# The rows of an expert beyond 128: from a turned form with split weights to plain float32 products in four column groups

**Profile.** One profiled execution on the slowest core, in us unless ns is written; L12 is line 12 of the kernel. 1 busy time (PEld: TensorE's weight loads), 2 busy tenths in 40 slices (PEclk: granted clock), 3 DMA queues, 4 the chain that ended last, 5 costly groups with the idle time before them and its releaser, 6 DMA issues.

```text
span 2035.6 us, 34387 instructions
## 1 busy us (share of the span) xinstructions
PE 1990.2 (98%) x12290; PEld 1758.1 (86%) x12291; DVE 1564.0 (77%) x1944; ACT 1105.8 (54%) x1273; POOL 116.9 (6%) x104
## 2 busy tenths in 40 slices
PE   7999999999999999999999999999999999999998
PEld 6879877777778788999999988888999888999876
DVE  6866535343457594888888899999888898888998
ACT  6532433333345423555655577777655777655776
POOL 0000000000000000300000010100100100000250
PEclk9999999999999999999999999999999999999999
DMA  5312623232322123977787799999877899877993
GB/s 199 104 63 94 261 90 96 89 98 88 101 80 88 63 73 106 263 271 259 239 284 254 247 330 390 350 385 363 284 265 263 284 391 355 276 265 248 320 396 157
DMA packets 218751, 449.50 MB, mean 221 GB/s; under 512 B 13264, under 2 KB 64480, under 8 KB 218704
## 3 DMA queue, kind: packets, MB, share of 16 engines
q1 hardware_dynamic: 210560, 421.05, 59.3%
q0 software_dynamic: 8144, 27.82, 3.6%
HBM read 431.87 MB, written 16.96 MB: 220 GB/s over the span
## 4 chain that ended last, share of the span: by engine, by line
PE 86%; DVE 8%; issue 2%; ACT 1%; DMA 1%; DVEq 0%; SPq 0%; ACTq 0%; POOLq 0%
PE ps L617 17%; PE ps L619 17%; PE ps L618 17%; PE ps L959 15%; PE ps L976 8%; PE ps L961 6%; PE ps L978 3%; PE ps L686 1%; DVE w_lo L1837 1%; DVE w_lo L1840 1%; DMA raw<-in_moe_w_dram 1%; DVE w_lo L1400 1%; DVE ex L1421 0%; PE ps L641 0%; PE ps L880 0%
## 5 line engine op out<-in xcount | busy, mean ns | idle before, releaser
L959 PE MATMUL ps<-xt,w_hi 128*128 128x304 f32 x1792 | 451.2, 342 | 0.4 <-issue 0.4
L1837 DVE TENSOR_TENSOR w_lo<-raw,w_hi 128x1024 fp32r<-128x1024 f32 x336 | 408.9, 1217 | 53.3 <-ACT w_hi L1250 50.2
L1250 ACT ACTIVATE w_hi<-raw 128x1024 fp32r<-128x1024 f32 x340 | 357.7, 1052 | 119.7 <-PE ps L961 70.3
L961 PE MATMUL ps<-xt,w_lo 128*128 128x152 f32 x1792 | 418.1, 233 | 0.0
L1840 DVE TENSOR_TENSOR w_lo<-raw,w_hi 128x1024 fp32r<-128x1024 f32 x336 | 408.5, 1216 | 0.0
L1252 ACT ACTIVATE w_hi<-raw 128x1024 fp32r<-128x1024 f32 x340 | 357.0, 1050 | 3.5 <-DMA raw<-in_moe_w_dram 3.3
L961 PEld LDWEIGHTS ps<-xt,w_lo 128*128 128x128 f32 x1792 | 342.6, 191 | 0.1
L959 PEld LDWEIGHTS ps<-xt,w_hi 128*128 128x128 f32 x1792 | 336.9, 188 | 0.7 <-issue 0.6
L617 PE MATMUL ps<-act_hi,w_hi 128*128 128x512 f32 x608 | 243.2, 400 | 5.0 <-DVE act_lo L1441 5.0
L619 PE MATMUL ps<-act_hi,w_lo 128*128 128x512 f32 x608 | 241.0, 396 | 0.0
L618 PE MATMUL ps<-act_lo,w_hi 128*128 128x512 f32 x608 | 240.9, 396 | 0.0
(11 more groups left out here) (351 smaller groups left out, 3216.9 us busy)
## 6 DMA issues: line engine op xcount, KB each, us to landing
raw<-in_moe_w_dram SPq DMA_DIRECT2D x672, 512.0 KB, 5.5
raw<-in_w_in_dram SPq DMA_DIRECT2D x19, 1024.0 KB, 5.2
raw<-in_ffn_w_gate_dram SPq DMA_DIRECT2D x11, 1024.0 KB, 5.4
raw<-in_ffn_w_up_dram SPq DMA_DIRECT2D x11, 1024.0 KB, 5.4
raw<-in_ffn_w_down_dram SPq DMA_DIRECT2D x11, 1024.0 KB, 4.9
raw<-in_w_out_dram SPq DMA_DIRECT2D x8, 1024.0 KB, 5.0
y_rows<-mult POOLq DMA_DIRECT2D x1, 8192.0 KB, 28.8
y_rows<-yacc POOLq DMA_DIRECT2D x7, 512.0 KB, 5.2
```

What stands on the lines that cost most here:

```text
L959: pe.matmul(pairs_of(ps[:, bank, 0:2 * NW]), hi_[:, k % 4, f * P:(f + 1) * P], xt[:, k, :, 0:NW], start=k == 0, stop=False)
L961: last = pe.matmul(ps[:, bank, NW:2 * NW], lo_[:, k % 4, f * P:(f + 1) * P], xt[:, k, 0, 0:NW], start=False, stop=k == KT - 1)
L1250: act.activation(slot_hi[p % 6][:, 0:half], raw6(p)[:, 0:half], ACT.Copy).then_inc(w_hi_half, 1)
L1837: dve.tensor_tensor(slot_lo[p % 6][:, 0:half], raw6(p)[:, 0:half], f32(slot_hi[p % 6][:, 0:half]), ALU.subtract)
```

**Timings so far.**

- median of 3 runs: 2038.23 us (2035.92 to 2040.43)
- the profiled execution: 2037.31 us, its span 2035.6 us
- first matmul of the first item, last of the last: at 825.9 and 2016.6 us of the span
- TensorE (PE) busy: 98% of the span
- VectorE (DVE), ScalarE (ACT) busy: 77%, 54%
- DRAM read: 431.87 MB

**Reference program.**

```python
top_logit, top_e = lax.top_k(logits, TOP_K)          # TOP_K = 2 of N_EXPERTS = 8
gates = jax.nn.softmax(top_logit, axis=-1)
...
def expert_block(args):
    xb, e = args
    return (jax.nn.silu(xb @ w1[e]) * (xb @ w3[e])) @ w2[e]
...
y = jax.ops.segment_sum(y_rows.astype(F32) * row_gate[:, None], row_tok, num_segments=n + 1)[:n]
```

**Change tried.** The limit goes from 152 to 160 rows (`NW = P + 32`), and the turned form is dropped. Every item is now the plain one for its first 128 rows. If it has more, the up to 32 tail rows are done beside that as plain float32 products, the 32 tail rows being the stationary columns; the 512 columns of a chunk (or the 1024 of the output) are cut into four, and each quarter's result goes to its own 32 partitions of PSUM. They read the weights as loaded, not the split parts, so that a raw buffer must now be kept until they are through (`raw_used`, which SP waits for).

```diff
-NW = P + 24
+NW = P + 32
...
+HELD = MOE0
...
                         sp.wait_ge(w_lo_done, at_ + (MOE0 - 5))
+                        sp.nop(nofuse=True)
+                        sp.wait_ge(raw_used, at_ + (HELD - 5))
...
+            def open_tail_rows():
+
+                pe.matmul(ps[:, 7, 0:2], idt[0:HD, :], idt[0:HD, HD:HD + 2], start=True, stop=True)
+
+            def tail_up(kind, p, c_at):
+
+                for half in range(2):
+                    pe.wait_ge(w_lo_done, c_at + (MOE0 + p + half + 1))
+                    piece = raw6(p + half).rearrange("p (k n) -> p k n", k=4)
+                    for k in range(4):
+                        for j in range(4):
+                            last = pe.matmul(ps[TAIL * j:TAIL * (j + 1), 3 - kind, 0:P],
+                                             xtail[:, 4 * half + k, :], piece[:, k, j * P:(j + 1) * P],
+                                             start=half == 0 and k == 0,
+                                             stop=half == 1 and k == 3, skip_group_check=True)
+                last.then_inc(raw_used, 2)
+
+            def tail_turn(q):
+                pe.wait_ge(tail_hidden, q + 1)
+                pe.transpose(ps[:, 2, P:2 * P], hid_t, idt[:, :]).then_inc(tail_turned, 1)
+
+            def tail_down(q, p, c_at):
+                pe.wait_ge(tail_copied, q + 1)
+                for f in range(4):
+                    if f % 2 == 0:
+                        pe.wait_ge(w_lo_done, c_at + (MOE0 + p + f // 2 + 1))
+                    piece = raw6(p + f // 2).rearrange("p (k n) -> p k n", k=2)
+                    for g in range(4):
+                        last = pe.matmul(ps[TAIL * g:TAIL * (g + 1), 7, 0:GW], ht_t[:, f, :],
+                                         piece[:, f % 2, g * GW:(g + 1) * GW],
+                                         start=False, stop=False, skip_group_check=True)
+                last.then_inc(raw_used, 2)
...
+            def item(n, tail):
+                pe.wait_ge(xt_lo_done, n + 2)
+                for half in range(2):
+                    up(0, half, half, n * IP)
+                pe.wait_ge(xtail_ready, n + 2)
+                pe.wait_ge(item_out, n * 8 + 4)
+                if tail:
+                    open_tail_rows()
+                    tail_up(0, 0, n * IP)
+                for half in range(2):
+                    up(1, half, 2 + half, n * IP)
+                if tail:
+                    tail_up(1, 2, n * IP)
                 with pe.Fori(0, EC - 1) as c:
                     q, at_ = n * EC + c, n * IP + c * 6
                     pe.wait_ge(se_ready, q * 2 + 2)
                     for half in range(2):
-                        up(0, 0, half, 4 + half, at_, True)
-                    turn(0, q, 2)
+                        up(0, half, 4 + half, at_)
+                    if tail:
+                        pe.wait_ge(tail_silu, q + 1)
+                        tail_up(0, 4, at_)
+                    turn(q)
+                    if tail:
+                        tail_turn(q)
                     for half in range(2):
-                        up(0, 1, half, 6 + half, at_, True)
-                    down(0, 0, q, 8, at_, 3, False)
-                    down(0, 1, q, 8, at_, 3, True)
+                        up(1, half, 6 + half, at_)
+                    if tail:
+                        pe.wait_ge(tail_copied, q + 1)
+                        tail_up(1, 6, at_)
+                        tail_down(q, 8, at_)
+                    for half in range(2):
+                        down(half, q, 8, at_)
...
+                turn(q)
+                if tail:
+                    tail_turn(q)
                 for b in range(2):
                     turn_rows(b, n + 1)
...
+                if tail:
+                    tail_down(q, 4, at_)
                 for half in range(2):
+                    down(half, q, 4, at_)
+                if not tail:
+                    pe.sem_inc(tail_turned, EC)
...
+            pe.sem_inc(raw_used, HELD)
```

On ACT the tail adds a silu of 128 columns a chunk, the copy of the transposed tail (`tail_copy`) and, at the end of an item, four copies out of PSUM; on DVE a multiply of 128 columns (`hidden_tail`). In an item without a tail ACT adds the item's whole count to `raw_used` when it enters it:

```diff
+            def tail_silu_of(q, pieces):
+
+                act.wait_ge(raw_used, pieces)
+                act.activation(gate_t, ps[:, 3, 0:P], ACT.Silu).then_inc(tail_silu, 1)
+
+            def tail_copy(q):
+                act.wait_ge(tail_turned, q + 1)
+                act.activation(ht_t.rearrange("p f t -> p (f t)"), ps[:, 2, P:2 * P], ACT.Copy) \
+                    .then_inc(tail_copied, 1)
+
+            def tail_rows_out(n):
+
+                act.wait_ge(yacc_free, n + 1)
+                act.wait_ge(raw_used, n * IP + (IP + HELD))
+                for g in range(4):
+                    act.activation(yacc[0:TAIL, 1, g * GW:(g + 1) * GW], ps[TAIL * g:TAIL * (g + 1), 7, 0:GW],
+                                   ACT.Copy).then_inc(item_out, 1)
...
+                if not tail:
+                    act.wait_ge(raw_used, n * IP + HELD)
+                    act.sem_inc(raw_used, IP)
...
+            def hidden_tail(q, pieces):
+
+                dve.wait_ge(raw_used, pieces)
+                dve.wait_ge(tail_silu, q + 1)
+                dve.tensor_tensor(hid_t, gate_t, ps[:, 2, 0:P], ALU.mult).then_inc(tail_hidden, 1)
```

More of the change, by code:

```diff
@@ L190, in build @@
         raw2 = sb("raw2", [P, 3, PIECE])
[L191 to L196, removed]
+        xt = sb("xt", [P, KT, 2, P], F32R)
+        xtail = sb("xtail", [P, KT, TAIL])
+        gated = sb("gated", [P, 2 * CW + 2 * P])
+        gate_e, hid_e = gated[:, 0:CW], gated[:, CW:2 * CW]
+        gate_t, hid_t = gated[:, 2 * CW:2 * CW + P], gated[:, 2 * CW + P:2 * CW + 2 * P]
         assert base[0] <= mix0
@@ L1320, in item_one @@
                     round_ahead(9, at_)
-                    turned(0, q, 2)
+                    turned(q)
+                    if tail:
+                        tail_copy(q)
                     act.wait_ge(w_used, at_.pieces + (MOE0 + 6))
-                    silu_block(0, 2)
+                    silu_block()
+                    if tail:
+                        tail_silu_of(q + 1, at_.pieces + (6 + HELD))
                     for p in range(10, 14):
                         round_ahead(p, at_)
-                turned(0, n * EC + (EC - 1), 2)
@@ L1371, in _ @@
+                if tail:
+                    tail_rows_out(n)
+                else:
+                    act.sem_inc(tail_silu, EC)
+                    act.sem_inc(tail_copied, EC)
             with act.Fori(0, n_items) as n:
-                turned_form = act.value_load(items[0:1, bass.ds(n + 48, 1)], min_val=0, max_val=1)
-                with act.If(turned_form > 0):
-                    item_turned(n)
+                with_tail = act.value_load(items[0:1, bass.ds(n + 48, 1)], min_val=0, max_val=1)
@@ L1375, in _ @@
+                with act.If(with_tail > 0):
+                    item(n, True)
                 with act.Else():
-                    item_one(n)
+                    item(n, False)
             act.wait_ge(tail_ready, 1)
@@ L2018, in build_chosen, with item @@
                         .then_inc(chosen_ready, 1)
-            def item_one(n):
+            def item(n, tail):
                 for p in range(4, 8):
@@ L2023, in item_one @@
                 dve.wait_ge(w_used, n * IP + (MOE0 + 4))
-                hidden(0, n * EC, 2)
+                hidden(n * EC)
+                if tail:
+                    hidden_tail(n * EC, n * IP + (4 + HELD))
                 with dve.Fori(0, EC - 1) as c:
@@ L2039, in item_one @@
                     dve.wait_ge(w_used, at_ + (MOE0 + 10))
-                    add(0, 1, 2)
+                    add(1)
                 q, at_ = n * EC + (EC - 1), n * IP + 6 * (EC - 1)
-                turned(0, q, 2)
-                for b in range(2):
-                    turned_rows(b, n + 1)
+                turned(q)
+                turned_rows(n + 1)
                 rest_ahead(8, at_)
                 dve.wait_ge(y_ps, q * 3 + 3)
-                add(0, 0, 2)
+                add(0)
@@ L2099, in low_part @@
+                add(1)
+                rows_complete(q, tail)
             def low_part(i):
```

519 lines of the change are left out of this document (130 added, 389 removed).

**Predicted.** TensorE, busy 98% of the span, was taken as the bound: dropping the turned form saves 209.5 us, the tail costs 174.0 and picking products 0.4, so 35.1 is saved: 2002.2 profiled, 2003 in the median, range 1988 to 2045.

**After the run.** The edit saved 1.5% of the run time.

The changed kernel takes 2008.55 us in the median of four runs (2007.25 to 2010.76), the kernel before 2039.33; the ratio is 0.985, with a 95% interval of 0.9831 to 0.987. A second series, on the chip of the first experiments, gave 2010.33 and 0.9857 (0.9842 to 0.9872). The forecast was 2003, the range 1988 to 2045: faster, as the likeliest case had it, by 31 us instead of 35. The profiled execution took 2008.42 us (span 2006.7); the prediction's sum for one was 2002.2, so there are 6.2 us to explain.

The account below looks back on a forecast made before the run.

Parts of the forecast that it names:

- the likeliest case: Whole kernel: the forecast of 2003 us, faster by 35.1 us, given a chance of 0.66.
- The main term: Tail products on TensorE: four column groups side by side, 5.57 us a chunk, 155.9 us in 28 chunks.
- The 2.8 ns per record taken from L746: Tail rounds: time added to streaming per record, counted four times a round, giving 117.9 and 224.5 ns.
- A block's entry and exit with its first round: Each tail block on TensorE: 0.23 us for redividing the array and the first load, 13.8 us for four items.
- The transposition: One more transposition a chunk on TensorE: 0.11 us each, 3.1 us for 28 chunks.
- nothing is charged: Weight loads that SyncE holds back for raw_used: the added wait was put at no cost to TensorE.
- the cover: Tailed chunks: a refilled gate piece is split at 16.7 us, wanted at 23.2, so 6.5 us of lead.
- PE wants the pieces only a chunk later: Plain items: loads beyond the first six pieces may be held back, but TensorE needs them only 17 us later.
- Two groups at a time: Rival in the 40 rounds of a chunk: only two groups stream together, +155.9 us, 2159; chance 0.16.
- starts in pairs and rounds of 144 ns or more: Signs in the tail products that would show the forecast wrong; 118 ns a round was expected.
- Weight loads in the open: Rival in the 1120 tail rounds: each pays its load unhidden, +28 to +56 us, 2031 to 2059; chance 0.08.
- Late pieces: Rival at chunk starts: loads 8 us later than worked out, TensorE waits 1 us in 28 chunks, 2031; chance 0.10.

Follow-up runs that it names:

- tailed_last: The changed kernel with the experts taken in the opposite order, so that the last item is a tailed one: 2012.73 us, ratio 0.9877.
- before_turned_last: The kernel before the change with the experts in the opposite order, so that its last item is a turned one: 2050.72 us.
- two_groups: The changed kernel with the tail products reordered, first all of column groups 0 and 1, then all of 2 and 3: 2096.11 us.
- near_branch: The changed kernel with VectorE's two last-item branches swapped, so that the plain form stands first in the code: 2009.24 us.
- tailed_last_near: tailed_last with the two branches of TensorE's loop swapped as well, so that the plain form stands first: 2001.89 us, ratio 0.9826.

**Why the prediction was right, and where it was off.**

**The main term, right, and 4% to 8% too high.** Four column groups stream side by side: 109.3 ns a round of 128 columns (forecast 117.9) and 215.8 for 256 (224.5). The 2.8 ns per record taken from L746 come once a round, not four times. A block's entry and exit with its first round cost 0.22 us, where 0.23 was forecast: a `tail_up` adds 1.97 us, 1.749 of it rounds. A chunk's 32 and 8 rounds are 5.22 us instead of 5.57. The transposition takes 0.16 where 0.11 was put, and a block with a `tail_down` in it 0.32 beyond its rounds, where 0.23 was put. Chunk against chunk that is 5.92 instead of 6.14, 6.2 us less in 28 chunks.

**Given back at the items' ends.** 2.4 us of waits for `tail_copy` (L921), 2.8 of a jump of PE after the first tailed item, 0.5 ahead of `open_tail_rows` (L895): 5.7 us, none in the forecast. That the tailed items came to 663.25 against 663.8 is thus two errors that cancel, and in part luck: the profiles whose first seven items run the same code have 663.2 to 670.4.

**The step that failed: "nothing is charged" for `raw_used`.** In tailed chunks the cover was there, 7.4 to 7.9 us where 6.5 had been worked out. For a plain item behind a tailed one the text said that PE wants the pieces only a chunk later. That holds for items 3 and 6, at 122.16 us; it fails in the last, which also has 4 MB of gathers and eight additions and so no room to catch up: +3.8. Of it, by differences between profiles, DVE's jump is about 1.0. The rest goes with late pieces, gathers and additions together, and vanishes in a last item that has room (`tailed_last`); how it divides among them is not shown. That `raw_used` makes the pieces late is read from SP's waits and issue times; a kernel without the hold was not tried, since the tail reads the raw buffers.

**Not the change's: the end.** +3.6 for the clock in one execution of the two that were profiled unchanged; the kernel before shows such a fall too (`before_turned_last`).

**The rivals.** Two groups at a time: its marks, starts in pairs and rounds of 144 ns or more, are not there, and `two_groups` shows what comes near it, 2096. Weight loads in the open: the rounds have no room for them. The Trainium skill (TensorE: Matmul & The Clock Gate, Part 3: Packing small matmuls) says that they overlap only where the row group differs; here the four groups share their rows and a round takes 109 ns with all loads inside, so the measurement decides against it. Late pieces: wrong in its place (no chunk start waits for a piece in a tailed item), right in kind, in the last item.

**What to carry to other kernels.**

Small stationary blocks go side by side when neighbours in the instruction order write to different column groups; price a round at one group's streaming time, and the block's entry and exit at what one row shows. When a buffer gets a second reader, look beyond the chunk that reads: add up the bytes that the later release moves into the next stage, and ask whether that stage has a DMA or an engine with room for them. And follow a held buffer round the whole ring of in-order queues, not piece by piece.

**What the runs showed of the hardware that was not expected.**

A branch to a form that stands further on in the code stalled its engine. DVE stood 6.1 us in the changed kernel and 3.0 in the one before, PE 6.1 us ahead of a first item in the form that stands second in the code. 0.1 us was left once the form taken stood first, for DVE in `near_branch` and for PE in `tailed_last_near`. What sets the length stays open: DVE's long jump had the DMA at 375 GB/s beside it and the short one 92, but PE's had only 40 on average. The Trainium skill (Runtime: NRT & Kernel Launch, Instruction fetch mechanics) says that a taken branch to a page not yet at hand fetches it by DMA before the engine goes on; the single packet of the instruction queue in DVE's gap agrees.

Products for another pair of column groups started ahead of earlier ones that waited for their own groups: in `two_groups` 0.32 us before the last of these. The records name no group; this is read from the starts, which form two rows of 16 rounds, 109 ns apart after the first step, one from 0 and one from 1347 ns.
